# A mask addition moved from VectorE to GpSimd, context tiles two rows later, and weight splits one step earlier in the branch stages

## The diff under test

Four edits. (1) The addition of the column mask to the position biases (128x3072) goes from VectorE to GpSimd, and the load of the biases is now issued when VectorE has zeroed its pads in `a_u`, not when the last row of the stage before is complete. (2) The context tiles, two to each of rows 1 to 4 of `ffn_out1`, are now two to each of rows 3 to 6, on GpSimd and on ScalarE. (3) In the last branch stage ScalarE's `ahead` for an even row m stands before the rounding of row m, not after it. (4) In all branch stages VectorE's `ahead` stands before each even row, not after each odd row.

```diff
             for l in range(DEPTH):
-                b, n = out_bank("mlp_out0b" if l else "ffn_out1", KD - 1)
-                pool.wait_ge(acc_full[b], n + (USED["mlp_out0b" if l else "ffn_out1"][b] + 1))
+                pool.wait_ge(rpb_place, l + 1)
                 pool.dma_start(a_rpb.rearrange("p a b -> p (a b)"), rpb_in[l]).then_inc(rpb_landed, 16)
+                pool.wait_ge(rpb_landed, 16 * (l + 1))
+                pool.wait_ge(consts_landed, 16)
+                nc.gpsimd.tensor_tensor(a_rpb, a_rpb, con("na_mask", 0, GRID).unsqueeze(1).broadcast_to([P, 48, GRID]),
+                                        ALU.add).then_inc(rpb_ready, 1)
```

```diff
                 V.memset(a_u[:, :, 0:HALO], 0.0))
-                V.memset(a_u[:, :, HALO + S:], 0.0)
-                dve.wait_ge(rpb_landed, 16 * (l + 1))
-                V.tensor_tensor(a_rpb, a_rpb, con("na_mask", 0, GRID).unsqueeze(1).broadcast_to([P, 48, GRID]), ALU.add).then_inc(rpb_ready, 1)
+                V.memset(a_u[:, :, HALO + S:], 0.0).then_inc(rpb_place, 1)
```

```diff
# GpSimd, both_sums
-                    if 1 <= m <= KD // 2:
-                        ks = (2 * (m - 1), 2 * (m - 1) + 1)
+                    if 3 <= m < KD - 1:
+                        ks = (2 * (m - 3), 2 * (m - 3) + 1)
# ScalarE, ffn(1), after the square of row m
-                        if 1 <= m <= KD // 2:
+                        if 3 <= m < KD - 1:
                             act.wait_ge(ctx_gain_ready, 1)
-                            for k in (2 * (m - 1), 2 * (m - 1) + 1):
+                            for k in (2 * (m - 3), 2 * (m - 3) + 1):
                                 act.wait_ge(ctx_scaled, k + 1)
```

```diff
# ScalarE, last branch stage
                 for m in range(KD):
+                    if m % 2 == 0:
+                        ahead(f"branch{l}2", m // 2)
                     freed(f"branch{l}2", m % 4, m // 4)
                     go(h_at[N][0][:, m, 0:N], a_y[:, m, 0:N], ACT.Copy).then_inc(h_rounded, 1)
-                    if m % 2 == 0:
-                        ahead(f"branch{l}2", m // 2)
```

```diff
# VectorE, each branch stage
                     for m in range(KD + 2 * (br == 2)):
+                        if m % 2 == 0 and m < KD:
+                            ahead(st, m // 2)
                         if br == 2 and m >= 2:
                             dve.wait_ge(h_rounded, rounded.next())
                             V.tensor_tensor(h_at[N][1][:, m - 2, 0:N], ...)          # h_lo
...
                             V.tensor_tensor(o, o, g, ALU.add).then_inc(acc_free[m % 4], 1)
-                        if m % 2:
-                            ahead(st, m // 2)
```

More of the change, by code:

```diff
@@ L450, in program @@
         c_landed, c_ready, mod_summed, c_copied = sem("c_landed"), sem("c_ready"), sem("mod_summed"), sem("c_copied")
-        rpb_ready = sem("rpb_ready")
+        rpb_ready, rpb_place = sem("rpb_ready"), sem("rpb_place")
         head_summed, head_spread, head_turned = sem("head_summed"), sem("head_spread"), sem("head_turned")
```

## The program it belongs to

```python
for l in range(DEPTH):                      # DEPTH = 2
    h  = modulate(rmsnorm_2(x,  norm1_g[l]), sh1, sc1)
    hc = modulate(rmsnorm_2(xc, norm1_g[l]), csh1, csc1)
    a, naq, nak, nav, gq, gk, gv, gates = split_in(h @ w_in[l])
    br_a = conv_branch(a, ...)              # 31-tap convolution
    br_b = na_latent(..., na_rpb[l]) @ w_na_out[l]   # position bias and column mask on the scores
    br_c = gqa_latent(q, k, ...) @ w_gqa_out[l]
    x = x + g1 * merge(br_a, br_b, br_c, gates, w_out[l])   # (sum of sigmoid(gate) * branch) @ w_out
    x = x + g2 * swiglu(modulate(rmsnorm_2(x, norm2_g[l]), sh2, sc2), w_ffn_in[l], w_ffn_out[l])
    # in layer 0 the context xc goes through the same blocks
return rmsnorm_2(x, final_g)
```

## Where the time went without the edit

| what | value |
|---|---|
| time, median of 3 runs | 2149.47 us (2148.19 to 2151.81) |
| the profiled execution, its span | 2151.81 us, 2150.0 us |
| PE busy | 2032.9 us (95%) |
| VectorE (DVE) busy | 1517.8 us (71%) |
| ScalarE (ACT) busy | 877.3 us (41%) |
| GpSimd (POOL) busy | 358.6 us (17%) |
| mask addition L1890 on DVE, 2 times | 3.295 us each, at 757.4 and 1637.6 us |
| PE's waits for `h_lo` of L1524 (normalised rows) | 12.4 us in 5 waits, longest 4.2 |
| PE's waits for `h_lo` of L1981 (last branch to out) | 3.2 us in 3 waits, longest 2.0 |

### Profiler output for the unedited kernel

The page is one execution under the profiler, slowest core; times in us unless marked ns, Lnnn a source line. Parts: engine busy times, 40 slices in busy tenths (PEclk is TensorE's granted clock), DMA queues, the critical chain, the costliest instruction groups (busy, mean ns, idle before and its releaser), DMA issues.

```text
span 2150.0 us, 34028 instructions
## 1 busy us (share of the span) xinstructions
PE 2032.9 (95%) x13052; PEld 1784.2 (83%) x13052; DVE 1517.8 (71%) x2771; ACT 877.3 (41%) x1386; POOL 358.6 (17%) x342
## 2 busy tenths in 40 slices
PE   6899999978999999988999999999998998999998
PEld 6789999857999988745788878888887865999998
DVE  6568887687888559865867658575666866675554
ACT  4634444244444522276432332212224337644443
POOL 0003334001333700000000122201231000004223
PEclk9899999979999999999999999999998999999999
DMA  6345565603545522201444325454553310544552
GB/s 233 134 164 189 195 235 193 220 11 119 197 183 211 200 98 79 79 1 40 157 172 170 118 72 197 162 196 177 188 219 131 118 59 11 180 175 163 189 192 93
DMA packets 46991, 318.14 MB, mean 148 GB/s; under 512 B 5008, under 2 KB 8080, under 8 KB 9488
## 3 DMA queue, kind: packets, MB, share of 16 engines
q1 hardware_dynamic: 45568, 309.58, 39.5%
q0 software_dynamic: 1296, 6.82, 0.9%
HBM read 315.33 MB, written 1.05 MB: 147 GB/s over the span
## 4 chain that ended last, share of the span: by engine, by line
PE 72%; DVE 19%; ACT 4%; issue 4%; DVEq 1%; DMA 0%; POOL 0%; ACTq 0%
PE ps L646 69%; DVE w_lo L1537 7%; ACT arena L1142 3%; PE ps L891 2%; DVE arena L1694 1%; DVE arena L1692 1%; DVE small L1736 1%; DVE ps L1690 1%; DVE arena L1756 1%; DVE ps L1703 1%; DVE ps L1725 1%; DVE arena L1909 1%; ACT L1142 1%; DVE arena L1644 1%; ACT w_hi L1142 1%
## 5 line engine op out<-in xcount | busy, mean ns | idle before, releaser
L646 PE MATMUL ps<-h_hi,w_hi 128*128 128x256 f32 (+1 forms) x2616 | 837.7, 320 | 32.9 <-DVE h_lo L1524 12.4
L646 PE MATMUL ps<-h_lo,w_hi 128*128 128x256 f32 (+1 forms) x2616 | 826.3, 316 | 0.0
L646 PE MATMUL ps<-h_hi,w_lo 128*128 128x256 f32 (+1 forms) x2616 | 825.6, 316 | 0.0
L1537 DVE TENSOR_TENSOR w_lo<-ring,w_hi 128x1024 fp32r<-128x1024 f32 x457 | 577.0, 1269 | 332.3 <-ACT w_hi L1142 330.7
L1142 ACT ACTIVATE w_hi<-ring 128x1024 fp32r<-128x1024 f32 x457 | 475.0, 1054 | 526.5 <-PE ps L646 483.9
L646 PEld LDWEIGHTS ps<-h_hi,w_hi 128*128 128x128 f32 x2616 | 499.0, 191 | 75.7 <-issue 21.1
L646 PEld LDWEIGHTS ps<-h_lo,w_hi 128*128 128x128 f32 x2616 | 498.7, 191 | 33.5 <-issue 0.5
L646 PEld LDWEIGHTS ps<-h_hi,w_lo 128*128 128x128 f32 x2616 | 498.8, 191 | 33.4
L1142 ACT ACTIVATE arena<-ps 128x512 f32<-128x512 f32 (+2 forms) x246 | 140.9, 575 | 391.3 <-PE ps L646 343.9
L646 PE MATMUL ps<-hid_hi,w_hi 128*128 128x256 f32 (+1 forms) x736 | 224.6, 305 | 0.6 <-DVE w_lo L1537 0.6
L646 PE MATMUL ps<-hid_lo,w_hi 128*128 128x256 f32 (+1 forms) x736 | 224.2, 305 | 0.0
(11 more groups left out here) (192 smaller groups left out, 2036.5 us busy)
## 6 DMA issues: line engine op xcount, KB each, us to landing
ring<-wstream SPq DMA_DIRECT2D x290, 1024.0 KB, 4.8
arena<-c_in POOLq DMA_DIRECT2D x7, 512.0 KB, 4.5
arena<-rpb POOLq DMA_DIRECT2D x2, 1536.0 KB, 6.5
x<-x_in SPq DMA_DIRECT2D x2, 1024.0 KB, 12.3
out<-arena SPq DMA_DIRECT2D x8, 128.0 KB, 2.0
cst<-consts SPq DMA_DIRECT2D x1, 928.0 KB, 12.1
prm<-params SPq DMA_DIRECT2D x1, 580.0 KB, 10.6
ring<-wstream SPq DMA_DIRECT2D x1, 512.0 KB, 3.5
```

The lines of the kernel that those rows point to most:

```text
L646: ins = nc.tensor.matmul(*a, **k)
L1537: V.tensor_tensor(w_lo[:, job % SPLITS, :], raw_job(job), w_hi[:, job % SPLITS, :].bitcast(F32), ALU.subtract).then_inc(weights_ready, 1)
```

## A guess before measuring

PE, 95% busy, was taken as the bound, so only hand-over waits count. Context tiles 2, ring 2.7 and 1.7, plus 0.5 give about +6.9 us, or 2156 us, 8 in 10 between 2151 and 2160.

## On the chip

Change in run time: +0.84%.

| | before | after |
|---|---|---|
| time, median | 2148.83 us (2144.62 to 2151.81, 4 runs) | 2168.49 us (2163.68 to 2171.51, 4 runs) |
| ratio to before, 95% interval | | 1.0084 [1.0063, 1.0103] |
| profiled execution, its span | 2151.81 us, 2150.0 us | 2175.02 us, 2173.2 us |
| PE busy | 2032.9 us (95%) | 2043.8 us (94%) |
| GpSimd busy | 358.6 us | 372.3 us |

The change costs 19.7 us by the medians; 7 us were forecast. The time before is here the median of four runs.

What follows compares the result with a forecast made beforehand.

Steps and rivals of the forecast that it cites:

- the direction: Whole kernel: slower, chance 0.74, against 0.17 for within 0.2% and 0.09 for faster by over 0.2%.
- the ring: Branch stages: VectorE awaits weights rounded behind the odd row; a row pair takes 4.9 us, not 3.8; +2.7 (layer 1), +1.7 (layer 0).
- The mask addition on GpSimd costs 0 to 1 us: Mask addition, both layers: on GpSimd it runs beside a busy VectorE, for 0 to 1 us of loss.
- The slack: Behind the mask addition VectorE sat idle 2.26 us, so shortening VectorE by 3.3 us gains nothing in either layer.
- The late context tiles cost 3 us at the hand-over, less 1 us: Hand-over to layer 0: last tiles hang on row 6, table load follows; squares end 3 us later, net about +2 us.
- the credit of 1 us: Context-tile stage: TensorE's short waits for late weights, some 1.6 us, may come back, leaving net about +2 us.
- The first two branch stages cost nothing: First two branch stages: no loss named for them; the ring's terms were +2.7 us in layer 1, +1.7 in layer 0.
- Only the waits at hand-overs count: Whole kernel: PE is 95% busy and the edits remove nothing from it, so only hand-over waits count.
- The strongest way to the other side: Early rounding closes no ring, PE's 3.2 us of waits at last h_lo go, 1.6 us come back: 2145 us.

## Review

### Why the prediction was wrong: the direction and the ring held, three losses were mis-sized

The forecast was slower by 7 us, and the kernel got slower by 19.7 us (2168.49 against 2148.83). The main cause is not one but three independent losses. Each part, made alone in the kernel before, cost 4 us (mask addition, ratio 1.0019), 5.6 us (context tiles, 1.0026) and 9.2 us (weight splits one step earlier, 1.0043), together 0.88%, within the interval of the measured 0.84%. Each of these ratios is uncertain by about 0.17%. By them the earlier split of the weights is the largest. In the trace of the changed kernel the mask addition stands beside it: the stretches that it acts on grew by 9.3 us, those of the earlier split by 9.4 us and the hand-over behind the context tiles by 5.2 us.

1. *The mask addition on GpSimd costs 0 to 1 us, as its 3.3 us on VectorE were slack.* The slack was right: VectorE's idle time behind it grew from 2.26 to 5.56 us. The price on GpSimd was the step that failed. It was taken as a mild slowing of engines that run side by side. Instead one GpSimd instruction of 6.87 us held a `w_lo` of VectorE so that two took 7.67 us instead of 2.36, and one of 7.38 us stretched an `h_lo` from 0.48 to 5.53 us; both got on only when the GpSimd instruction had ended. Instructions of VectorE with one operand in PSUM passed in the meantime. Cut into 12 pieces, the same addition took GpSimd 13 us in layer 1 and cost 0.0 and 1.0 us in the stretches of layer 0 and 1 from the first `h_lo` to the first convolution tap, where in one piece it cost 3.0 and 5.8 us. So it is exclusion for the length of an instruction. That is what the Trainium skill states in "SBUF — State Buffer", section "SBUF: two separate sides": the pair of ports that VectorE and GpSimd share is an exclusive lock, taken by a VectorE instruction with two SBUF inputs (against a GpSimd one that reads SBUF) or by a GpSimd instruction, and kept for the whole instruction. The trace agrees, with the 5.53 us above. The trace before had shown it small. Its GpSimd and VectorE near the end of `ffn_out1`:

```profile
733.27 1.60 POOL L560 TENSOR_TENSOR arena<-arena 128x256 f32<-128x256 f32 x1
...
738.18 0.74 POOL L560 TENSOR_TENSOR arena<-arena 128x256 f32<-128x256 f32 x1
...
729.80 4.47 DVE L1537 TENSOR_TENSOR w_lo<-ring,w_hi 128x1024 fp32r<-128x1024 f32 x3 [4.09 <-ACT w_hi L1142]
```

GpSimd's addition of 738.18, alone, took 0.74 us. The one of 733.27 began beside the last of three `w_lo`, which ran until 734.27, and took 1.60 us.

The hold also needs the two to meet, and the later load of the biases, part of the same edit, saw to that. VectorE sat idle for 9.32 us in layer 0 while GpSimd waited 7.02 us for the load. By these numbers an estimate is that with the load issued as early as before (740.57) the 6.87 us of addition could have run in that gap; in layer 1, started with the 5.56 us of idle time, it would still have run into a `w_lo` by about 1.5 us. No run had the early load, so how much of the loss is due to it is not shown.

2. *The late context tiles cost 3 us at the hand-over, less 1 us.* The mechanism was right: the last two tiles hang on row 6, and the table load of 1.28 us for Sqrt comes out of hiding behind them. From GpSimd's end of row 6 to the last square it took 4.2 us (740.16 to 744.38), near the 4.0 forecast. The term was mis-sized all the same. From VectorE's last row to the first `h_lo` it took 12.4 us instead of 7.2, +5.2 us, and with this edit alone just the same. Three things make the difference. The forecast took over the times of the kernel before, in which GpSimd ended row 6 0.35 us behind the start of VectorE's last row (740.62 against 740.27). In the changed kernel GpSimd, which works 8.9 us on a row with context tiles (it began rows 4, 5 and 6 at 718.33, 727.20 and 736.10) while the rows came every 8.48 us, fell back to 1.45 us behind it (740.16 against 738.71). That and the 0.2 us above are why the squares ended 5.67 us after the start of the last row instead of 1.27 (+4.4, and 3 forecast). Then, after a wait of 3.17 us instead of 0.45, TensorE's token sums ran at half the granted clock instead of full: from the last square to VectorE's first step it took 1.96 us instead of 1.14. And the credit of 1 us did not come. It was drawn from 1.6 us of TensorE's waits for late weights in that stage; the trace before has 1.6 us of them between 590 and 800 us, but only 0.2 us between 689 and 742, which is `ffn_out1`, and nearly all the rest ahead of it.

3. *The ring of rounding and splitting costs 2.7 us in layer 1 and 1.7 us in layer 0.* This was right in mechanism and nearly in size: a turn took 4.92 us (4.9 forecast), and the two stages +2.9 and +2.8 us. In layer 0 TensorE's wider matmuls hid less of it than was taken off; with the earlier split alone 0.7 us came back right behind the stage there, in the changed kernel none. With ScalarE's half of the edit alone no ring closed, a turn took 3.39 us and the kernel was faster, 0.9981 [0.9968, 0.9994]; so the loss is VectorE's wait for rounded weights before the even row, behind ScalarE's rounding of the odd row.

4. *The first two branch stages cost nothing.* That was left unsaid, and wrong in layer 1. In the first of them VectorE waited 4.22 us for weights that ScalarE rounds behind its SiLU of the layer norm, and TensorE 1.06 us for a bank; then it ran at 118 instead of 113 ns a matmul through the next two branches, 3.7 us in all. With the edit kept out of these stages the profile had those 3.7 us back, though the time (1.0037 against 1.0043) was not clear of the other.

5. *Only the waits at hand-overs count.* TensorE's waits alone do not carry the loss. After a stall it may go on at the slower pace, 118 ns a matmul of 256 columns, at the same granted clock, for a stage or to the end: 6.5 us in one MLP stretch in both profiles of kernels with the earlier split alone, everywhere or in the last branch stage only. The changed kernel's own profile has the slower pace in `ffn_out1` and in the branches of layer 1, not in that MLP. What sets the pace was not found; it changes without any edit too (in kernels that leave `ffn_out1` alone its rows took 51.0 or 52.9 us), which is one reason why a single profile is uncertain by some microseconds.

The strongest way to the other side that the forecast named was that no ring closes, the last split no longer stands ahead of the last `h_lo`, and 1.6 us of TensorE's waits come back: 2145 us. ScalarE's half of the edit alone measured 2143.58 us, 4 us under the kernel before. That the two numbers are close is luck: only the first condition holds there. The last split still stands ahead of the last `h_lo`, and TensorE's longest wait at that place is 1.65 us instead of 2.03. The stage became 1.4 us shorter, and 2.8 us came in the stretch behind it, where the clock stood at its lower level for 1.4 us instead of 5.8. The ring needs VectorE's half as well.

### What to carry to other kernels

Before an operation is moved from VectorE to GpSimd, look at how long its one instruction is and which VectorE instructions with two SBUF operands will start inside it: each can be held until it ends. Cut it into pieces as short as the wait that the path can bear, and look whether its input can be there early enough for it to run while VectorE is idle. Before "prefetch earlier" is written into two engines, follow the order on both: an engine that now waits for a prefetch must not be what releases the work that stands ahead of that prefetch on the other engine; here moving only the producer's side was the part that paid (2143.58 us, ratio 0.9981). And work that is moved to the end of a stage takes from the hand-over all that was hidden in it, here a table load.

### What the runs showed of the hardware that was not expected

- GpSimd's one 128x3072 addition took 6.86 to 7.47 us and held back a VectorE instruction by about 5 us; 12 pieces of 128x256 took 12.35 and 13.06 us, as the engines took turns.
- At a granted clock of 0.99 to 1.00, TensorE follows one 256-column matmul with the next after 113 or after 118 ns, a whole stage long (a job of 24 in 2.72 or 2.83 us). A stall of 1.06 us was followed by the change from the first to the second in both profiles that had it.
- Many intervals between two instructions repeat to 0.01 us between profiles of different kernels (28.50 and 28.50, 12.41 and 12.41), so a ledger of such intervals tells far more than the total, which varies by more than 10 us between runs of one kernel (2143.88 to 2158.26). Not all do: the first row of `ffn_out1`, ahead of every edit, began at 681.7 to 689.3 us in the eight profiles.
- Stalls near a stage's start came with more time at the lower clock, and sometimes less of it later: in the stretch from first `h_lo` to first tap of layer 1 the mean granted clock fell from 0.89 to 0.83 in the changed kernel, while with the mask addition alone on GpSimd the untouched stretch behind the first tap of layer 0 became 1.7 us shorter.
